# Gated delta layer: the first convolution tap on ScalarE, row differences on VectorE, and keys and queries scaled after the second mask

**Profiler page.** One profiled execution on the slowest core, in us unless ns is written; L12 is line 12 of the kernel. 1 busy time (PEld: TensorE's weight loads), 2 busy tenths in 40 slices (PEclk: granted clock), 3 DMA queues, 4 the chain that ended last, 5 costly groups with the idle time before them and its releaser, 6 DMA issues. The chain is left out here.

```text
span 4014.5 us, 59872 instructions
## 1 busy us (share of the span) xinstructions
PE 3774.6 (94%) x22882; PEld 2613.4 (65%) x22882; DVE 2725.5 (68%) x5090; ACT 1344.1 (33%) x2873; POOL 984.5 (25%) x606
## 2 busy tenths in 40 slices
PE   8999999998899999998899999997999999999987
PEld 5565555555566666665778887886666665666644
DVE  5566666656777777764677777776256677778885
ACT  1222222222111111112333333333245565565563
POOL 0444344434233434322122222212000000000000
PEclk9999999999999999999999999998999999999999
DMA  7333343343666656526645445432210000000000
GB/s 262 136 140 139 127 153 121 117 147 110 204 177 185 177 158 179 166 102 222 205 148 163 145 153 159 153 108 79 72 37 32 24 32 24 27 25 19 19 3 29
DMA packets 371745, 469.89 MB, mean 117 GB/s; under 512 B 125125, under 2 KB 274954, under 8 KB 371338
## 3 DMA queue, kind: packets, MB, share of 16 engines
q1 hardware_dynamic: 371466, 466.04, 36.0%
HBM read 417.52 MB, written 48.47 MB: 116 GB/s over the span
## 5 line engine op out<-in xcount | busy, mean ns | idle before, releaser
L443 PE MATMUL e_ps<-arena 128*128 128x386 f32 (+1 forms) x1960 | 654.3, 487 | 3.7 <-DMA arena<-l_w_in 1.5
L443 PEld LDWEIGHTS e_ps<-arena 128*128 128x128 f32 x1960 | 364.8, 191 | 248.6 <-issue 19.6
L443 PE MATMUL o_ps<-arena 128*128 128x320 f32 x1624 | 464.3, 438 | 17.8 <-DVE arena L474 4.2
L443 PEld LDWEIGHTS o_ps<-arena 128*128 128x128 f32 x1624 | 302.1, 192 | 148.9 <-issue 21.2
L3016 PE MATMUL s_ps<-s_w_out,arena 128*128 128x512 f32 x512 | 240.7, 607 | 0.0
L2811 PE MATMUL s_ps<-hT_in,arena 128*128 128x128 f32 x2016 | 234.2, 275 | 0.0
L2811 PEld LDWEIGHTS s_ps<-hT_in,arena 128*128 128x128 f32 x2016 | 230.4, 192 | 2.4 <-issue 1.4
L835 PE MATMUL e_ps<-e_w_out,e_gt 128*128 128x512 f32 x512 | 223.7, 595 | 0.0
L1407 PE MATMUL o_ps<-o_w_out,o_gt 128*128 128x512 f32 x512 | 222.3, 592 | 0.0
L3468 DVE SCALAR_TENSOR_TENSOR s_acc<-s_Lg,arena,s_acc 128x512 f32<-128x512 f32 (+3 forms) x266 | 167.7, 680 | 51.3 <-ACT s_Lg L3258 47.2
L3258 ACT ACTIVATE s_Lg<-s_ps 128x512 f32<-128x512 f32 (+3 forms) x304 | 146.2, 546 | 167.8 <-PE s_ps L3131 146.8
(11 more groups left out here) (588 smaller groups left out, 7382.9 us busy)
## 6 DMA issues: line engine op xcount, KB each, us to landing
arena<-l_w_in SPq DMA_DIRECT2D x48, 1024.0 KB, 7.8
arena<-weight_sums SPq DMA_DIRECT2D x64, 768.0 KB, 4.6
arena<-w_in SPq DMA_DIRECT2D x48, 768.0 KB, 4.5
arena<-l_w_in SPq DMA_DIRECT2D x32, 1040.0 KB, 8.3
xb<-x SPq DMA_DIRECT2D x64, 512.0 KB, 6.1
arena<-l_w_in SPq DMA_DIRECT2D x16, 1544.0 KB, 9.0
arena<-l_w_in SPq DMA_DIRECT2D x16, 1280.0 KB, 7.7
arena<-weight_sums SPq DMA_DIRECT2D x32, 520.0 KB, 3.5
```

The lines of the kernel that those rows point to most:

```text
L443: m = pe.matmul(bank[(g + k) % 2][:, 0:self.n], rows[:, kk * P:(kk + 1) * P], cols[:, kk, :], start=(kk == 0 and k in (0, 1, 4)), stop=(kk ...
```

**Starting point.**

- median of 3 runs: 4021.23 us (4017.95 to 4027.68)
- profiled execution: 4016.24 us, span 4014.5 us
- PE busy: 3774.6 us, 94% of the span
- DVE busy: 2725.5 us, 68%
- ACT busy: 1344.1 us, 33%
- POOL busy: 984.5 us, 25%
- delta layer in the span: about 1866 to 2860 us
- output rows of the first and the last block (L2602): start at 2015.0 and 2846.8 us, so 55.5 us a block

**Task.**

```python
h = rmsnorm(x, g_pre) * (1 + scale) + shift
proj = h @ w_in                                  # qkv 1536 wide, z 512, b 4, a 4 for this part
qkv = silu(causal_conv(qkv, conv_w))             # 4 taps over the rows
q, k, v = split(qkv, 3)                          # 4 heads of 128, chunks of 64 rows
q = l2norm(q) * 128 ** -0.5;  k = l2norm(k)
beta = sigmoid(b);  g = -exp(a_log) * softplus(a + dt_bias);  gc = cumsum(g)   # within a chunk
decay = exp(where(causal, gc_i - gc_j, -inf))
lmat = where(strict, (k * beta) @ k.T * decay, 0)
tmat = inverse(lmat + eye)                       # unit lower triangular, 64x64
u = tmat @ (v * beta);  w = tmat @ (k * beta * exp(gc))
attn = q @ k.T * decay
for each chunk:                                  # S [128, 128] per head is carried
    v_new = u - w @ S
    o = (q * exp(gc)) @ S + attn @ v_new
    S = S * exp(gc_last) + (k * exp(gc_last - gc)).T @ v_new
o = rmsnorm(o, g_norm) * silu(z)
```

**Change tried.**

- The first of the four convolution taps (twelve tiles) goes from VectorE to ScalarE, at the end of the block before, as activations with a scale per partition. VectorE's other 36 taps are split as 12 ahead of the rounds and 6 to 9 in each of the first three rounds.
- The spread of g over the heads goes from GpSimd to ScalarE.
- The row differences of the seven-product scheme go from GpSimd to VectorE.
- The scaling of keys and queries by their decays stays on GpSimd, but is done in the block that uses them, behind the second mask, and no longer at the end of the block before.
- The normalising of q and k comes ahead of the scaling of the output rows, and the multiplication of the decays by the mask is split off and put ahead of a `combine`.
- In the projection the z columns come third and no longer second, TensorE takes one unit more ahead of R and one more ahead of the transposes of q and k, and the `combine` steps are placed to match. The steps ahead of the first block are reordered in the same way.

```diff
--- before.py
+++ after.py
@@ -140,7 +140,7 @@
-    UNITS = (3, 2, 3)
+    UNITS = (3, 3, 2)
...
     def width(self, g):
-        return ZH if g == 1 else 384
...
-    def diff_rows(self, pool, m, n):
+    def diff_rows(self, dve, m, n):
 
         if n == 0:
-            pool.wait_ge(*self.hT_ready.upto(m, 4))
-            pool.tensor_tensor(self.s3, self.a11, self.a21, ALU.subtract).then_inc(*self.xdiff.inc())
+            dve.wait_ge(*self.hT_ready.upto(m, 4))
+            dve.tensor_tensor(self.s3, self.a11, self.a21, ALU.subtract).then_inc(*self.xdiff.inc())
         else:
-            pool.wait_ge(*self.xsum.upto(m, 2))
-            pool.tensor_tensor(self.s4, self.a12, self.s2, ALU.subtract).then_inc(*self.xdiff.inc())
+            dve.wait_ge(*self.xsum.upto(m, 2))
+            dve.tensor_tensor(self.s4, self.a12, self.s2, ALU.subtract).then_inc(*self.xdiff.inc())
 
...
@@ -2105,6 +2110,8 @@
                 made.then_inc(*T_turned.inc())
                 if opening:
                     own.turn(pe, m, 0, hb, bank[0:2], ident, h_ready)
+                elif m:
+                    fill(1)
                 pe.wait_ge(*R_ready.upto(i))
                 for s in range(5):
                     pe.wait_ge(*Lm_ready.upto(i, s + 1))
@@ -2173,7 +2180,7 @@
                 made.then_inc(*o_made.inc())
                 if not b.last:
                     turn_qk(j)
-                    fill(5)
+                    fill(6)
                     turn_normalised(j)
                     fill(1)
...
                 act.activation(xrs[:, p:p + 1], xrs[:, p:p + 1], ACT.Exp, scale=-0.5).then_inc(*xss_ready.inc())
+
+            def first_tap(i):
+
+                own.wait_rows(act, i // 2)
+                act.wait_ge(*past_ready.upto(i))
+                if i:
+                    act.wait_ge(*rows_made.upto(i - 1))
+                for t in range(12):
+                    act.activation(cT[:, t, :], cv[i % 4][:, t, 0:P], ACT.Copy, scale=convw[:, 0, t:t + 1])\
+                       .then_inc(*(tap_ready if t == 11 else o).inc())
+
+            def spread_g(i):
+                act.wait_ge(*g_ready.upto(i))
+                for h in range(4):
+                    act.activation(gU[:, h, :], seg[:, 0, :], ACT.Copy, scale=g[:, h:h + 1])\
+                       .then_inc(*(gU_ready if h == 3 else o).inc())
 
             def softplus(i):
...
                         own.second(act, bank, 3 * m)
+                    if m and not opening and s == 1:
+                        own.second(act, bank, 3 * m + 1)
                     act.wait_ge(*X_made.upto(i, s + 1))
                     act.activation(X[:], by_chunk[2], ACT.Copy).then_inc(*X_ready.inc())
@@ -2337,11 +2366,9 @@
                         norm_x(i + 5)
                     if s == 2 and not b.last:
                         decay_sums(j, q)
-                    if s == 3:
-                        if m and not opening:
-                            own.first(act, bank, 3 * m + 2)
-                        if not b.last:
-                            silu_step(j, 0)
+                        spread_g(j)
+                    if s == 3 and not b.last:
+                        silu_step(j, 0)
                     if s == 4 and not b.last:
                         decay_columns(j)
                         silu_step(j, 1)
@@ -2350,10 +2377,14 @@
                 act.activation(wT[:, :, DC:P], by_chunk[5], ACT.Copy).then_inc(*wT_ready.inc())
                 act.activation(u[:], by_head[3], ACT.Copy).then_inc(*u_ready.inc())
                 if m and not opening:
-                    own.second(act, bank, 3 * m + 2)
+                    if i:
+                        act.wait_ge(*gz_ready.upto(i - 1))
+                    own.first(act, bank, 3 * m + 2)
                 if not b.last:
                     silu_step(j, 2)
                     decays(j)
+                    if m and not opening:
+                        own.second(act, bank, 3 * m + 2)
                 else:
                     nxt.keep(act, o, bank, 1, 2, eps)
                     nxt.copy_latent(act, bank[4], 1)
@@ -2368,12 +2399,11 @@
                 if not b.last:
                     root_qk(j)
                 if opening:
-                    act.wait_ge(*gz_ready.upto(i))
                     own.first(act, bank, 3 * m + 1)
                 if not b.last:
                     copy_qT(j)
-                if opening:
-                    own.second(act, bank, 3 * m + 1)
+                if i + 2 < BLOCKS:
+                    first_tap(i + 2)
                 if b.last2:
                     nxt.keep(act, o, bank, int(b.last), 3, eps)
                 o.end_block()
...
-
-                o.settle()
-                for t in range(12):
-                    if j == 0:
-                        m = dve.tensor_scalar(cT[:, t, :], cv[i % 4][:, t, 0:P], convw[:, 0, t:t + 1], None, ALU.mult)
-                    else:
-                        m = dve.scalar_tensor_tensor(cT[:, t, :], cv[i % 4][:, t, j:j + P], convw[:, j, t:t + 1], cT[:, t, :],
-                                                     ALU.mult, ALU.add)
-                    m.then_inc(*(conv_ready if j == 3 and t == 11 else o).inc())
+                    dve.tensor_copy(cv[(i + 1) % 4][:, :, 0:3], cv[i % 4][:, :, P:P + 3]).then_inc(*past_ready.inc())
+
+            def convolve(i, first, last):
+
+                if first == 12:
+                    dve.wait_ge(*tap_ready.upto(i))
+                for n in range(first, last):
+                    j, t = divmod(n, 12)
+                    if t == 0:
+                        o.settle()
+                    dve.scalar_tensor_tensor(cT[:, t, :], cv[i % 4][:, t, j:j + P], convw[:, j, t:t + 1], cT[:, t, :],
+                                             ALU.mult, ALU.add).then_inc(*(conv_ready if n == 47 else o).inc())
 
             def log_decay(i):
...
-            def mask_products(i):
+            def mask_decays(i):
 
                 dve.wait_ge(*dec_ready.upto(i))
                 dve.tensor_tensor(T[:], D1[:], over_heads(lev[:, 0, :], 4), ALU.mult).then_inc(*o.inc())
+
+            def mask_products(i):
                 dve.wait_ge(*kk_made.upto(i))
                 o.settle()
                 dve.tensor_tensor(T[:], by_chunk[4], T[:], ALU.mult).then_inc(*o.inc())
...
@@ -2527,9 +2567,14 @@
 
                 dve.tensor_tensor(attn[:], by_chunk[6], D2[:], ALU.mult).then_inc(*attn_ready.inc())
                 m, opening = projected(i)
+                if i % 2 and projected(i - 1)[0]:
+                    own.combine(dve, bank, 3 * projected(i - 1)[0] + 2, 4)
+                if m and not opening:
+                    own.combine(dve, bank, 3 * m + 1, 0)
+                taps = (12, 24, 30, 39, 48) if opening else (12, 24, 32, 40, 48)
                 if not b.last:
                     add_dt_bias(j)
-                    convolve(j, 0)
+                    convolve(j, *taps[0:2])
                 dve.wait_ge(*R_ready.upto(i))
                 for s in range(5):
                     dve.wait_ge(*RX_made.upto(i, s + 1))
@@ -2542,31 +2587,22 @@
                         dve.tensor_copy(nxt.vec, bank[6][0:4, 0:384]).then_inc(*nxt.vec_ready.inc())
                     if b.last and s == 3:
                         nxt.normalise(dve, 1)
+                    if opening and s == 0:
+                        own.sum_rows(dve, m)
                     if s == 0 and not b.last:
                         log_decay(j)
-                    if opening:
-                        if s == 0:
-                            own.sum_rows(dve, m)
-                        if s == 1:
-                            own.combine(dve, bank, 3 * m, 0)
-                        if s == 3:
-                            own.combine(dve, bank, 3 * m, 1)
-                        if s == 4:
-                            own.combine(dve, bank, 3 * m, 2)
-                    elif m:
-                        if s == 0:
-                            own.combine(dve, bank, 3 * m + 1, 1)
-                            own.combine(dve, bank, 3 * m + 1, 2)
-                        if s == 1:
-                            own.combine(dve, bank, 3 * m + 1, 3)
-                        if s == 2:
-                            own.combine(dve, bank, 3 * m + 1, 4)
-                        if s == 4:
-                            own.combine(dve, bank, 3 * m + 2, 0)
+                    if opening and s == 2:
+                        own.diff_rows(dve, m, 0)
                     if s < 3 and not b.last:
-                        convolve(j, s + 1)
+                        convolve(j, *taps[s + 1:s + 3])
                     if s == 3 and i + 5 < BLOCKS:
                         make_h(i + 5)
+                    if opening and s in (1, 3, 4):
+                        own.combine(dve, bank, 3 * m, {1: 0, 3: 1, 4: 2}[s])
+                    if opening and s == 4:
+                        own.diff_rows(dve, m, 1)
+                    if m and not opening and s > 0:
```

(118 more changed lines are left out.)

8 lines of the change are left out of this document (3 added, 5 removed).

**Estimate beforehand.** TensorE sets the delta layer's pace, so its waits can be won: 4.1 us to about 2.0 over 13 blocks, 27 us, plus 2 to 4 from the last blocks, less a few for the mask chain: 3994 us, 80% range 3972 to 4022.

**After the run.** Run time went down by 1.0%.

The changed kernel takes 3982.26 us (median of 4 runs, 3979.9 to 3984.51), against 4024.45 us before (median of 4). The ratio is 0.9897, with a 95% interval of 0.988 to 0.9914: about 42 us, where 27 us were forecast; the time lies in the forecast range.

What follows compares the result with a forecast made beforehand.

Steps and rivals of the forecast that it cites:

- 2.1 were counted: TensorE's waits in each delta-layer block: 4.1 us were to fall to about 2.0, over 13 blocks 27 us.
- TensorE's waits for the remainder R and for the normalised queries: Delta layer, 1995 to 2740 us: waits of 40.5 and 14.5 us, or 3.0 and 1.1 us a block.
- The update of R is late: VectorE's rounds: R's update queues behind twelve taps of 466 ns, 5.6 us a set, making TensorE wait 3.0 us a block.
- giving the first tap to ScalarE and dealing the rest as eight: VectorE's rounds: taps fall from 5.6 us to 3.7 to 4.2 us a round, removing most of the 3.0 us wait.
- The first update will be about 1 us late: Ahead of the rounds: VectorE has 5.6 us of taps instead of about 2.5, delaying the first update about 1 us.
- Normalising earlier and one more unit: Ahead of the transposes of the normalised queries: should remove most of TensorE's 1.1 us wait a block.
- The mask chain shortens: Decay mask, 1023 ns beside GpSimd's scaling, runs earlier and apart from it; one unit less cover loses a few microseconds.
- ScalarE takes the first tap: ScalarE before copying R: twelve taps of some 0.3 us, about 3.5 us, just fit its 4.87 us of idling.
- The last blocks: Last blocks of the delta layer: expected to give 2 to 4 us more.
- The strongest case for slower: ScalarE's taps end too late, first update 3 us late; each block gains 4 us, loses 5: 4034 us; slower 0.12.

**Why the forecast had the right side and too small a gain.**

**The main cause of the 42 us is that GpSimd's work no longer stretches VectorE's convolution taps in the rounds of the inverse, five in each block of 128 rows.** Moving that work away is enough: in the kernel before, with only the spread of g, the row differences and the gate multiplications taken out of the rounds, and one more unit of projection ahead of the transposes, the time fell by 1.24% (3967.13 us, ratio 0.9876, interval 0.9859 to 0.9892), where the whole change gives 1.03%. The unit alone gave 0.12%, and the order of shift row and gate multiplications alone 0.45%; the rest comes from the spread of g, the row differences and what the four do together, which was not taken apart. Twelve taps take 3.24 us with GpSimd silent and 5.81 to 6.19 us beside it, and TensorE waited 33.9 us in twelve blocks for the update of the remainder R behind them; after the change it waits 14.6 us. The shorter sets of taps are not needed for the gain, but they are a second remedy: the gate multiplications put back into the rounds of the changed kernel cost nothing (ratio 0.9897). Whether shorter sets alone, with all of GpSimd's work left in the rounds, would have given the same was not run.

The forecast gain of 27 us was short because the waits fell by 2.7 us a block where 2.1 were counted, and the blocks by 3.0 us.

Point by point:

- *TensorE's waits for the remainder R and for the normalised queries are what can be won.* Right: these two fell by 32.5 us, and the twelve blocks by 36.4 us.
- *The update of R is late because twelve taps of 466 ns stand in each round, and giving the first tap to ScalarE and dealing the rest as eight cures it.* As the reason, this step failed. With all 48 taps back on VectorE, twelve a round, and the rest of the change kept, the kernel was still 1.19% faster than before. The 466 ns were a mean over taps with and without GpSimd's work beside them, and over durations that overlap: by busy time a tap cost 394 ns on average, so a set of twelve 4.7 us and not 5.6, and in sets it was 270 ns alone (3.24 us for twelve) and about 500 ns beside GpSimd. What the forecast left out of the change is the order on GpSimd; it read the scaling of keys as a matter of the decay mask alone. Shorter sets did make the kernel insensitive to the gate multiplications: these put back into the third round cost nothing (ratio 0.9897, as the change).
- *The first update will be about 1 us late, as twelve taps now stand ahead of it.* The size was right, 1.2 us a block, but by luck: the taps took 6.3 to 6.7 us, not 5.6, and only because the scaling had been put beside them. With the scaling put back into the block before they took 3.7 to 4.1 us, no such wait was left, and the kernel took 3948.8 us, ratio 0.9824. With no taps ahead and twelve in each round it took 3950.4 us, ratio 0.983. So the change gives back about 30 of the 70 us that its parts allow.
- *Normalising earlier and one more unit save 1.1 us a block.* The wait went, but its time was mis-sized. The unit alone brought that wait from 13.2 to 2.4 us in twelve blocks and gave about 0.9 us a block, yet the kernel gained 0.12% only: the same matmuls were busy for 637.4 us in place of 624.3, at a granted clock of 0.97 in place of 0.99. Normalising late in the changed kernel cost 5.4 us in twelve blocks, of which 3.7 us are again busy time of TensorE, and no difference in the medians that the runs tell apart.
- *The mask chain shortens, so one unit less of cover costs a few microseconds at most.* Right: the decay mask fell from 1023 to 416 ns, and no wait for the turn of T appears in the steady blocks. Its cause was the earlier normalising at least as much as the moved scaling: with the scaling moved back the mask still took 0.41 us.
- *ScalarE takes the first tap in about 3.5 us and just fits.* Right: 3.61 us, and ScalarE still idled 0.48 us ahead of copying R.
- *The last blocks give 2 to 4 us more.* Wrong: they lost 2.3 us. TensorE's idle time fell there from 28.6 to 26.8 us, but it was busy for 126.4 us in place of 122.2, at a granted clock of 0.84 in place of 0.90. With no projection units to fill the first round it waited 4.55 us for R behind the twelve taps beside the scaling, and the matmuls behind that wait took 1.12 us for sixteen in place of 0.68, as did those of the three rounds that followed. With no taps ahead of the rounds these blocks took 146.2 us, at 0.89.
- *Nothing was counted for the opening steps.* They gave 6.9 us. This was not tried by itself.

The strongest case for slower was that ScalarE ends late and the first update is 3 us late. Neither came: ScalarE was in time, and the first update was 1.2 us late.

The Trainium skill, page "SBUF — State Buffer", section "Who interferes with whom", says that a VectorE instruction with at most one SBUF input, outside the modes that use two ports, does not contend with GpSimd. The runs agree: with the scaling of keys moved beside the output rows, whose other input lies in PSUM, a head of these took 0.339 to 0.351 us, as before the change (0.340 to 0.350).

**What to carry to other kernels.**

Before work is moved off an engine because one of its operations looks dear, look at what ran beside each instance: the same twelve VectorE operations took 3.2 us alone and up to 6.7 us beside GpSimd, and a mean over both hides it. Put GpSimd's work where VectorE waits or reads PSUM, by its order in the program if nothing else; one pair of lines exchanged gave 0.45%. And where waits fall and the time does not, compare TensorE's busy time and granted clock for the same matmuls: with one more unit, 17.6 us less of idle time came with 13.0 us more of busy time.

**What the runs showed of the hardware that was not expected.**

- VectorE's taps with two SBUF inputs stretch by 2.57 us beside 3.39 us of GpSimd tensor operations. The taps with one SBUF input (a multiplication by a scalar per partition) stretch as well: twelve took 2.45 us with GpSimd silent and 5.56 to 6.04 us beside the scaling. Which mode of VectorE these ran in no run shows. Updates of T and R that read PSUM took 0.42 us beside a gate multiplication of GpSimd, as without it.
- Moving the first tap to ScalarE was worth about 20 us with GpSimd's work out of the rounds: with twelve taps in each round, 3970.0 us with the first tap on VectorE, where it lay beside the scaling, and 3950.4 us with it on ScalarE (ratios 0.9881 and 0.983, each to the kernel before). What it is worth with GpSimd still in the rounds was not run.
- With one more unit and nothing else changed, TensorE's matmuls behind a wait of 1.81 us ran at half speed for about 3 us (granted clock 0.72 between 2150 and 2156 us), and again once more in every pair of blocks, where a wait of 1.79 us at the same point in the kernel before had no such effect (1.00). After the whole change three of six pairs of blocks still took 1.5 us more than the others, at 0.98 in place of 1.00. What decides between them stays open.
